# Head-norm sums of squares on rounded parts, three plain pairs instead of four, and three changed orders

## The diff under test

The squares of a head-norm row are rounded (on ScalarE, into rows of `y_hi` or `y_lo` not yet in use), VectorE subtracts the rounded part from the full square, and TensorE adds two products with a rounded block matrix in place of one at full width. One plain pair a layer becomes a unit (19 units). The splits of the weights of the remaining plain pairs go from GpSimd to VectorE, and the orders of some of the preparations change: in the last plain pair, at the last unit of a chunk on ScalarE, and around the first half of a unit on VectorE.

```diff
-PLAIN = 4
+PLAIN = 3
...
-ROWS_OUT = ((1, 1, 1, 1, 1, 1, 1, 0), (2, 1, 1, 1, 1, 1, 1, 0), (0,) * KT)
+ROWS_OUT = ((1, 1, 1, 1, 1, 1, 1, 0), (1, 1, 1, 1, 1, 1, 1, 0), (0,) * KT)
...
+        def head_square(kind, c):
+
+            return y_lo[:, {"q": 6 if c else 3, "k": 7, "g": 7}[kind], :], y_hi[:, 6 if kind == "q" else 7, :]
... GpSimd
-                for t in range(T_FF + 2, T_FF + 2 * PLAIN):
-                    low(t)
                 for c, start in enumerate(OUT_AT):
                     for b, (i, kind) in enumerate(BLOCKS[c]):
-                        if b == len(BLOCKS[c]) - 1:
-                            low(start)
...
-                    low(start + 1)
+                    for m in range(2):
+                        low(start + m)
... ScalarE
-                            act.activation(zl[:, n % 3, :], row, ACT.Square).then_inc(row_made, 1)
+                            act.activation(zl[:, n % 3, :], row, ACT.Square)
+                            if n == 0:
+                                act.wait_ge(full["X"], after("X", "ubb", l))
+                            if n == 1:
+                                act.wait_ge(full["S"], after("S", ("sc", 1), l))
+                            act.activation(head_square("qk"[n % 3], c)[0], row, ACT.Square).then_inc(row_made, 1)
...
-                            act.activation(zl[:, 1, :], gla_o[:, i, :], ACT.Square).then_inc(gla_sq, 1)
+                            act.activation(zl[:, 1, :], gla_o[:, i, :], ACT.Square)
+                            act.activation(head_square("g", i)[0], gla_o[:, i, :], ACT.Square).then_inc(gla_sq, 1)
...
                         if kind == "S2":
...
+                            early = i == CHUNK_UNITS[c] - 1
+                            if early:
+                                highs_after(b)
                             if i:
                                 unit_high_rows(c, i - 1)
... VectorE
+                def head_square_low(kind, c):
+
+                    if kind == "g":
+                        dve.wait_ge(gla_sq, l * 2 + c + 1)
+                    else:
+                        dve.wait_ge(row_made, 1 + evacs(l, T_PAIR + 3 * c + (kind == "k")) + 1)
+                    i = int(kind != "q")
+                    hi_, lo_ = head_square(kind, c)
+                    dve.tensor_tensor(lo_, zl[:, i, :], hi_.bitcast(F32), ALU.subtract).then_inc(head_sq_low, 1)
...
                     for n in tiles_done(g):
+                        if n < 3 * PAIRS and n % 3 < 2:
+                            head_square_low("qk"[n % 3], n // 3)
                         low(T_PAIR + n + 2)
+                    for i in range(2):
+                        if g == 10 * i + 10:
+                            head_square_low("g", i)
... VectorE, plain pairs
+                    if j + 1 < PLAIN:
+                        low(g + 2)
                     if j == 0:
                         for k in range(KT):
                             scaled_rows(k)
...
                     if j == 2:
                         combo_low("t1")
                         row_differences("t2")
-                    if j == 3:
                         combo_low("b21")
+                        weight_sum(0, 0, "S1")
                         combo_low("t2")
-                        row_differences("t4")
-                        weight_sum(0, 0, "S1")
                         sum_block_low(0, 0, "S1")
...
+                    if j == PLAIN - 1:
+                        row_differences("t4")
                     late_mods("plain", j)
                     if j < PLAIN - 1:
+                        low(g + 3)
                         plain_low_rows(j)
... VectorE, units
+                        behind_s2 = slot_before(c, BLOCKS[c].index((i, "S4"))) or 0
+                        early = i and behind_s2 >= BLOCKS[c].index((i, "S2"))
+                        if early:
+                            first_half(c, i - 1)
                         sum_block_low(c, i, "S4")
                         weight_sum(c, i, "S3")
-                        if i:
+                        if i and not early:
                             first_half(c, i - 1)
... TensorE
-                            pe.matmul(X[:, 0:HALF], blocks, zl[:, int(kind != "qsum"), halves[n]], start=True, stop=True).then_inc(full["X"], 1)
+                            hi_, lo_ = head_square(kind[0], i)
+                            pe.matmul(X[:, 0:HALF], mats_r[:, 1, :], hi_[:, halves[n]], start=True, stop=False)
+                            pe.matmul(X[:, 0:HALF], mats_r[:, 1, :], lo_[:, halves[n]], start=False, stop=True
+                                      ).then_inc(full["X"], 1)
```

More of the change, by code:

```diff
@@ L193, in late_rows @@
             for m in range(KT):
-                take((l, "out", c, m), (ROWS_OUT[c][m] if l == 0 else int(c == 0 and m < 5)))
+                take((l, "out", c, m), (ROWS_OUT[c][m] if l == 0 else int(c == 0 and m < KT + 1 - CHUNK_UNITS[0])))
     assert not rest
@@ L373, in build @@
         w_lo = [sb(f"w_lo{p}", [P, KT * P], F32R) for p in range(2)]
+        with ExitStack() as first:
+            mats_r = sb("mats_r", [P, 4, P], F32R, first)
         mats = sb("mats", [P, 4, P])
@@ L416, in build @@
                 rows_n.append(sb(f"rows_n{i}", [P, HALF_K, T], F32, first))
+                sb(f"y_rest{i}", [P, KT - PLAIN - HALF_K, T], F32, first)
         y_hi, y_lo = sb("y_hi", [P, KT, T], F32R), sb("y_lo", [P, KT, T], F32R)
@@ L482, in build @@
         sq_made, sq_added, sum_zeroed = sem("sq_made"), sem("sq_added"), sem("sum_zeroed")
+        head_sq_low, blocks_made = sem("head_sq_low"), sem("blocks_made")
         gla_sq, root_made, norm_done = sem("gla_sq"), sem("root_made"), sem("norm_done")
@@ L1104, in _ @@
                         high(g + 3)
-                    else:
-                        block_high(0, 1)
                     if j in (1, 2):
                         combo_high(("t1", "t2")[j - 1])
+                    if j == PLAIN - 1:
+                        block_high(0, 1)
                     if j < PLAIN - 1:
@@ L1243, in _ @@
             dve.tensor_scalar(small_all[:, :, C_QG:C_QG + 1], small_all[:, :, C_QG:C_QG + 1], 64 ** -0.5, None, ALU.mult)
+            dve.tensor_copy(mats_r[:, 1, :], blocks).then_inc(blocks_made, 1)
             for l in range(DEPTH):
@@ L2184, in fill_x @@
                         if kind in ("qsum", "ksum", "gsum"):
[L2185 to L2188, removed]
+                            pe.wait_ge(blocks_made, 1)
+                            pe.wait_ge(head_sq_low, norms(l, (kind[0], i)) + 1)
                             claim("X", name)
-                            pe.matmul(X[:, 0:HALF], blocks, zl[:, int(kind != "qsum"), halves[n]], start=True, stop=True).then_inc(full["X"], 1)
+                            hi_, lo_ = head_square(kind[0], i)
+                            pe.matmul(X[:, 0:HALF], mats_r[:, 1, :], hi_[:, halves[n]], start=True, stop=False)
+                            pe.matmul(X[:, 0:HALF], mats_r[:, 1, :], lo_[:, halves[n]], start=False, stop=True
+                                      ).then_inc(full["X"], 1)
                         if kind == "pool":
```

## What the kernel has to compute

```python
def rms_norm(x, gain):
    xf = x.astype(jnp.float32)
    y = xf * lax.rsqrt(jnp.mean(xf * xf, axis=-1, keepdims=True) + NORM_EPS)
    return (y * gain.astype(jnp.float32)).astype(x.dtype)
...
    q_na = rms_norm(q_na.reshape(B, L, NA_HEADS, NA_HEAD_DIM), lw['q_norm_gain'])   # 8 heads x 64
    k_na = rms_norm(k_na.reshape(B, L, NA_HEADS, NA_HEAD_DIM), lw['k_norm_gain'])
...
    o = rms_norm(o_f + flip(o_b), norm_gain).astype(g.dtype)                        # 4 heads x 64
...
def swiglu(h, w_ffn_in, w_ffn_out):
    hg, hu = jnp.split(h @ w_ffn_in, 2, axis=-1)
    return (jax.nn.silu(hg) * hu) @ w_ffn_out      # w_ffn_in 1024 x 5632, w_ffn_out 2816 x 1024
```

## Baseline

| | |
|---|---|
| time, median of three runs | 1575.49 us (1575.33 to 1576.22) |
| the profiled execution | 1574.48 us, span 1572.7 us, granted TensorE clock 0.992 |
| TensorE busy | 1516.0 us (96%), 11944 products |
| VectorE busy | 1138.6 us (72%) |
| ScalarE busy | 725.8 us (46%) |
| GpSimd busy | 377.2 us (24%) |
| chain that ended last | TensorE 80%, VectorE 11%, ScalarE 3%, issue 2%, DMA 2% |

### Profiler output for the unedited kernel

How to read it: one execution, slowest core, us unless ns; L and a number is a source line. 1 busy time by engine, 2 the same in 40 slices (tenths; PEclk the granted TensorE clock), 3 DMA queues, 4 the chain that set the end, 5 groups by cost and what they waited for, 6 DMA issues and landing times.

```text
span 1572.7 us, 30218 instructions
## 1 busy us (share of the span) xinstructions
PE 1516.0 (96%) x11944; PEld 1444.7 (92%) x11944; DVE 1138.6 (72%) x2150; ACT 725.8 (46%) x1475; POOL 377.2 (24%) x210
## 2 busy tenths in 40 slices
PE   4989999999999999999999999999999999999999
PEld 3888988899999999999988888989999999999999
DVE  3674887868896887988678668796888766625641
ACT  4393555436452254145446646544455315523541
POOL 0000000054334333422540000003532343333332
PEclk9899999999999999999999999999999999999999
DMA  9236422121334234433232353212222521221223
GB/s 350 102 118 222 158 78 75 54 67 54 107 107 172 85 125 145 160 134 121 74 124 68 122 178 101 75 55 66 69 82 88 175 85 61 98 95 57 81 86 102
DMA packets 56045, 171.96 MB, mean 109 GB/s; under 512 B 6512, under 2 KB 16240, under 8 KB 55664
## 3 DMA queue, kind: packets, MB, share of 16 engines
q1 hardware_dynamic: 55920, 170.27, 31.6%
HBM read 166.44 MB, written 3.80 MB: 108 GB/s over the span
## 4 chain that ended last, share of the span: by engine, by line
PE 80%; DVE 11%; ACT 3%; issue 2%; DMA 2%; POOL 1%; SPq 0%; DVEq 0%; ACTq 0%; PEldq 0%
PE acc L1940 29%; PE acc L1923 10%; PE acc L2319 10%; PE bank_S L2319 7%; PE bank_P L2319 7%; PE acc L1905 3%; PE acc L2339 2%; PE banks_OX L2124 1%; PE banks_OX L2190 1%; PE bank_P L1862 1%; PE bank_S L2092 1%; DMA w_gm<-in_w_ada 1%; PE bank_P L2109 1%; DVE banks_OX L1624 1%; DVE w_lo L1702 1%
## 5 line engine op out<-in xcount | busy, mean ns | idle before, releaser
L756 POOL TENSOR_TENSOR w_lo<-w_raw,w_hi 128x1024 fp32r<-128x1024 f32 (+1 forms) x77 | 201.9, 2621 | 860.8 <-ACT w_hi L836 860.8
L836 ACT ACTIVATE w_hi<-w_raw 128x1024 fp32r<-128x1024 f32 (+2 forms) x121 | 122.9, 1016 | 326.6 <-PE acc L1940 235.8
L1940 PE MATMUL acc<-y_lo,w_hi 128*128 128x320 f32 x794 | 180.9, 309 | 0.0
L1940 PE MATMUL acc<-y_hi,w_hi 128*128 128x320 f32 x794 | 180.8, 309 | 0.0
L1605 DVE SCALAR_TENSOR_TENSOR x<-acc,mods,x 128x320 f32<-128x320 f32 (+2 forms) x192 | 72.7, 434 | 145.2 <-PE acc L1940 114.2
L1923 PE MATMUL acc<-h_hi,w_hi 128*128 128x322 f32 (+1 forms) x512 | 164.8, 322 | 2.3 <-DVE w_lo L1306 1.9
L1923 PE MATMUL acc<-h_lo,w_hi 128*128 128x322 f32 (+1 forms) x512 | 161.4, 315 | 0.5 <-PE bank_P L1862 0.5
L1923 PE MATMUL acc<-h_hi,w_lo 128*128 128x322 f32 (+1 forms) x512 | 160.7, 314 | 0.0
L1045 ACT ACTIVATE w_hi<-acc 128x512 fp32r<-128x512 f32 x144 | 86.0, 597 | 145.4 <-DVE acc L1694 72.2
L1702 DVE TENSOR_TENSOR w_lo<-acc,w_hi 128x512 fp32r<-128x512 f32 x144 | 99.3, 689 | 56.2 <-ACT w_hi L1045 55.0
L1940 PEld LDWEIGHTS acc<-y_lo,w_hi 128*128 128x128 f32 x794 | 132.7, 188 | 0.0
(11 more groups left out here) (351 smaller groups left out, 4024.7 us busy)
## 6 DMA issues: line engine op xcount, KB each, us to landing
w_raw<-in_w SPq DMA_DIRECT2D x86, 512.0 KB, 3.5
w_gm<-in_w_ada SPq DMA_DIRECT2D x40, 512.0 KB, 5.4
w_unit<-in_wu SPq DMA_DIRECT2D x40, 512.0 KB, 4.4
mod_w<-in_w_ada SPq DMA_DIRECT2D x40, 512.0 KB, 5.2
w_raw<-in_wu SPq DMA_DIRECT2D x32, 512.0 KB, 4.2
w_raw<-in_w SPq DMA_DIRECT2D x32, 448.0 KB, 3.4
bias<-in_bias SPq DMA_DIRECT2D x24, 384.0 KB, 4.1
w_ada<-in_w_ada SPq DMA_DIRECT2D x16, 512.0 KB, 13.8
```

Of the source, the lines that this page charges most:

```text
L756: pool.tensor_tensor(w_lo[p][:, 0:n], raw[p][:, 0:n], w_hi[p][:, 0:n].bitcast(F32), ALU.subtract).then_inc(lo_made[p], 1)
L836: act.activation(w_hi[p][:, 0:n], raw[p][:, 0:n], ACT.Copy).then_inc(hi_made[p], 1)
L1940: mm = pe.matmul(acc[p][:, half, 0:m.shape[-1]], w[:, k * P:(k + 1) * P], m, start=w is w_hi[p] and k == 0 and part is hi, stop=w is w_lo[ ...
```

## Forecast, written ahead of the run

The prediction took TensorE to set the time where the change acts: 1575.5 - 9.8 (sums) + 2 (VectorE's wait) - 1 (plain pair) - 1 (orders) = about 1566 us, range 1558 to 1576 us.

## Timing with the edit

New time over old: 1.0155, so slower.

| | before | after |
|---|---|---|
| time, median | 1575.41 us (1571.31 to 1576.22, 4 runs) | 1598.85 us (1598.16 to 1600.09, 4 runs) |
| ratio | | 1.0155, 95% interval 1.0141 to 1.0169 |
| span of the profiled execution | 1572.7 us | 1596.4 us |
| TensorE, VectorE, ScalarE, GpSimd busy | 1516.0, 1138.6, 725.8, 377.2 us | 1510.5, 1146.5, 743.7, 355.3 us |
| chain: TensorE, VectorE, ScalarE | 80%, 11%, 3% | 67%, 16%, 10% |

The change made the kernel 24 us slower, outside the range of 1558 to 1576 us. Ratios are taken over fast runs; one of the 19 executions of the kernel before that stand beside the first four experiments took 7397.73 us and is left out. TensorE has less to do, and part of the chain that ended last has moved from it to VectorE and ScalarE. TensorE's idle time rose from 1572.7 - 1516.0 = 56.7 us to 1596.4 - 1510.5 = 85.9 us.

What follows compares the result with a forecast made beforehand.

Steps and rivals of the forecast that it cites:

- TensorE sets the time in the mixers.: Mixers, 200 to 220 us: TensorE busy for all 20 us, VectorE working 16.23 and ScalarE 12.21.
- A sum 0.24 us shorter, 40 sums, 9.8 us.: Head-norm sums: two rounded products of 0.148 us replace one of 0.54 us; 20 sums a layer, 9.8 us less in all.
- VectorE now waits in order for ScalarE before its next weight split. I take back 2 us for that.: Mixers: VectorE's in-order wait for ScalarE before the next weight split was expected to cost 2 us.
- Both have idle time there: Head-norm sums: ScalarE squares and VectorE subtracts ten rows more a layer, both said to have idle time for it.
- The plain pair, 1 us, and the orders, 1 us.: Plain pairs: 1 us gained of 3.6 us from fewer products, and 1 us for the changed orders.
- The reading behind it: Plain pairs: GpSimd's splits stretch VectorE's operations; without them some 10 us a layer come back, enough for the splits taken over.
- The 3.6 us of fewer products: Plain pair: 96 products become 84, 1.8 us a layer, 3.6 us in all, if VectorE prepares the units in time.
- The way to slower that I named: Plain pairs: stretched operations have another cause, VectorE has about 45 us of work for pairs of 42.7 us; about 1580 us.

Runs made afterwards that it cites:

- the first four experiments: Head-norm sums alone on the kernel before: 1.0174; changed kernel with sums put back: 1.0002, subtraction one step later: 1.0017, one full-width product of the rounded square: 1.0172.

## Afterwards

### Why the prediction was wrong

The main cause: a wait in VectorE's instruction order. The change puts the subtraction of the rounded square ahead of the next tile's weight split, at the point where ScalarE has only just begun on the row. VectorE then stood idle 19.6 us in the first layer's mixers (140 to 330 us) for ScalarE's rounded square, 16.9 us of them ahead of a weight split, and what stood behind it (the weight split, the softmax reduction, the emptying of banks) reached ScalarE and TensorE late: in the whole run TensorE waited 23.0 us for the banks of the sums and scores, where it had not waited before. With that subtraction moved one step later, all work and products kept, these waits were 5.9 and 6.0 us, and the kernel took 1576.9 us, ratio 1.0017 (1.0005 to 1.0030), against 1598.85 us, 1.0155 (1.0141 to 1.0169). So the place costs 1.4%, about 22 of the 24 us.

Point by point:

- **"TensorE sets the time in the mixers."** Right of the kernel before, whose chain from 176 to 190 us holds TensorE alone, and taken too far: I priced the change as if that would stay so. After the change the chain from 177 to 190 us holds no TensorE work but ScalarE and VectorE in turn. VectorE's idle time before looked like room enough, 190 - 146.43 = 43.6 us from 140 to 330 us; a wait of 19.6 us in all still cost time, because work that TensorE and ScalarE needed stood behind each single wait.
- **A sum 0.24 us shorter, 40 sums, 9.8 us.** The size of one was right: 0.54 us on the chain before, 0.15 + 0.15 us in a kernel that leaves out the subtraction and the second square, so that nothing is added to VectorE and ScalarE. The gain of the kernel was smaller: with nothing added it came to about 7 us (1568.63 us, ratio 0.9955, 0.9939 to 0.9971, against 1.0002 for the changed kernel with only the sums put back to full width). With the added work at its bad place, going back to one full-width product a sum cost nothing that can be told from zero (1602.18 us, ratio 1.0172, 1.0154 to 1.0191).
- **"VectorE now waits in order for ScalarE before its next weight split. I take back 2 us for that."** This is the step that failed. The mechanism was named and its size was guessed instead of read: 2 us were taken back, and the place of the subtraction cost about 22 us. ScalarE's operations between the high part of the weights (which was all the split needed) and the rounded square are the shifted row, 1.42 us, the square, 0.74 us, and the second square, 0.72 us: some 2.9 us a row. Eight query and key rows in each of two layers have their subtraction ahead of a weight split, so up to 16 x 2.9 = 46 us of delay in VectorE's queue could have been read (an estimate; the linear-attention rows have theirs behind the split). How much of a delay reaches TensorE, no row of before tells; the 22 us that were lost are about half of this estimate. The Trainium skill, PSUM — Partial Sum Buffer, section "Engine vs sequencer instructions", says that ScalarE's, VectorE's and GpSimd's queues are strictly first in, first out; the trace agrees: a weight split whose input was there at about 163.3 us began at 166.80 us, behind a subtraction that had idled 3.50 us.
- **"Both have idle time there", so the added operations cost nothing of their own.** Also wrong, by less. With the subtraction left out the kernel took 1570.68 us (0.9974), with it at the later place 1576.9 us (1.0017): about 7 us for 20 subtractions of 0.83 us and what VectorE still waited ahead of them (5.9 us in the first layer's mixers). That is as much as the products gained. ScalarE's second square cost 0.2% by the medians (0.9974 against 0.9955 without it), which the intervals don't settle.
- **The plain pair, 1 us, and the orders, 1 us.** With only the sums put back to full width the changed kernel took 1574.23 us, ratio 1.0002 (0.9992 to 1.0012): no gain, and no loss. The reading behind it agrees with the trace after the change: with most of GpSimd's work in the plain pairs gone, VectorE's splits of 640 elements fell from 1644 to 1096 ns and the splits of the hidden rows from 1381 to 816 ns. The Trainium skill, SBUF — State Buffer, section "SBUF: two separate sides", says that VectorE and GpSimd share a pair of ports as an exclusive lock; the trace agrees in that two splits of 640 elements took 2.68 us with a GpSimd split beside them and 1.55 us with none, but no run here moved GpSimd's work alone. The 3.6 us of fewer products did not show in the time; why, no run isolates. In the second layer's feed-forward part TensorE waited 2.9 us for VectorE in the kernel with the sums put back and 1.7 us in the kernel before, which is a part of it.
- **The way to slower that I named** was the plain pairs, at about 1580 us. It is not what happened: the kernel with the plain pair and the orders alone is level with before. The way that did happen stood in my sum as a 2 us deduction.

### What to carry to other kernels

Price an operation added to an engine that runs in order by where it stands: read how long after the neighbour's input its own input is made, and multiply by how often, before calling the engine's idle time free; that is an upper bound (here 46 us, of which 22 were lost). Put the consumer of another engine's last result as late in the queue as its own consumer allows; here one step's shift of 20 operations of 0.83 us was worth 22 us. Idle time added up over a stretch does not say that a wait is free: VectorE had 43.6 us of it in 190 us, and a wait of 19.6 us made of pieces of up to 3.5 us still held up the engines behind it.

### What was not expected of the hardware

A busy row hid the gain. From 180 to 260 us TensorE counts as busy for 80.00 of 80 us in the kernel before and for 79.95 us in the kernel that has the shorter sums and leaves out the subtraction and the second square (1568.63 us). First before, then that kernel (length, busy TensorE, weight load, VectorE, ScalarE, GpSimd, clock, DMA share, GB/s):

```profile
180.00:220.00 40.00, 40.00 (x306) 35.49 (x304) 34.13 (x86) 25.25 (x54) 0.00 (x0) 1.00 0.32 103
220.00:260.00 40.00, 40.00 (x314) 36.18 (x313) 31.45 (x84) 22.77 (x51) 0.00 (x0) 1.00 0.23 74
```

```profile
180.00:220.00 40.00, 39.95 (x322) 36.46 (x320) 35.54 (x89) 25.23 (x55) 0.00 (x0) 1.00 0.31 105
220.00:260.00 40.00, 40.00 (x322) 36.92 (x321) 32.43 (x86) 24.93 (x54) 0.00 (x0) 1.00 0.23 73
```

The busy time is equal and the number of recorded products is not: 616 against 641 in the 80 us as one stretch (the two halves count those that cross 220 us twice). The changed kernel with only the sums put back has 617 there, at 79.97 us busy. A single product is recorded as 0.31 us long while the next starts 0.148 us later, so TensorE can stand as fully busy while its products come at uneven distances. Where a single trace reached the first layer's row sums does not price the gain either: 368.85 us with the shorter sums and 371.00 before, but 372.92 with the sums put back, in a kernel that takes no longer than before.
